# Value beside key and first gate beside first up: two half-K weight chunks of 512 columns in place of two full-K chunks of 256

## The chip, the cores and the metric

The kernel runs on one core of one Trainium2 chip, as one launch. The metric is the device time of that launch in microseconds (us). Three runs of the kernel before took 1324.22 us at the median, from 1323.99 to 1324.46 us.

## What is computed

The reference runs two hybrid layers and then a block of another kind over 256 tokens of width 1024, all in float32. The part that the change touches is, in each of the two layers:

```
h = rms_norm(x, g_mix)
b_a, c_a, x_a, u_p, q, k, v, ga, gp, gt = split(h @ w_in)     # k and v: 256 columns each
...
h2 = rms_norm(x, g_ffn)
gate, up = split(h2 @ w_gu)                                   # 2816 columns each
return x + (silu(gate) * up) @ w_down
```

Of `gate` and `up` only the first 256 columns each ("gate 0" and "up 0") are touched. `v`, `k`, gate 0 and up 0 each are a product of 256 tokens x 1024 with 1024 x 256.

## The kernel before, in words

**Matmuls in three parts.** A float32 operand is taken as a high part (rounded to the matmul's fp32r type) and a low part (what is left). A product is three matmuls: high x high, low x high and high x low. TensorE therefore issues, for each 128 rows of the contraction (a "k tile", eight of them) and each 128 rows of the stationary operand, three matmuls.

**The weight stream.** Weights come as chunks of 128 partitions x 2048 floats (1 MB) in the order of a table, `STREAM`. SyncE loads them into a ring of four slots (L619 to L628), ScalarE rounds each half of a chunk to the high part (`split_high`, L1437), VectorE subtracts to get the low part (`split_low`, L2025), and each half counts a semaphore up (`wh_ready`, `wl_ready`), for which TensorE waits in `high_wait` and `split_wait`. Split chunks live in two slots that alternate (`SLOT`); a split may start when the chunk two places earlier has been read, which the counter `job_done` tells. A few chunks are split early into other memory (`AHEAD`): gate 0 into `feed`, layer 1's value into `v_beside`.

**Jobs.** TensorE goes through `LAYER_JOBS` by hand-written order: value, key, four query jobs, two of key in another layout, the convolution branch, the pool branch, attention, `wo`, then eleven gate and up jobs. Job number k writes PSUM bank k % 4. An ordinary chunk holds all eight k tiles for 256 columns. Most jobs have the weights as the stationary operand and the tokens as the 256 or 512 moving columns (`project` L745, `project_both` L768). Value, key, gate 0 and up 0 are token-major: 128 tokens are stationary and the 256 weight columns move (`project_tokens` L866), 48 matmuls a job. Another token-major form, `project_rows` (L810), takes a chunk of four k tiles with 512 columns; before the change it serves the branch gates, `wa`, `wt` and `wo`.

**The four places.** Layer 0's value and key run at the very start, right after the transposes of the normalised input (L735); TensorE waits there for `h` one k tile at a time (`h_ready`, the low parts written by L2016). The other three places are alike and written in `two_token_jobs` (L927): gate 0 and up 0 of layer 0, value and key of layer 1, gate 0 and up 0 of layer 1. The norm of the second 128 tokens is still under way there, so TensorE first works on tokens 0 to 127 ("tile 0": L921, L925, then L877, L881), transposes tile 1's normalised rows in between (`turn_tile`, L723), and takes tile 1 last. `h` of a tile arrives in halves of four k tiles: the high half from ScalarE (L1486, `tile_high`), the low half from VectorE (`tile_low`, whose instruction has the helper's line L2023, `tile_ready`). VectorE's queue there also holds splits of the next weight chunks, with the same line.

**Behind gate 0 and up 0.** ScalarE takes the tanh of gate 0 (L1578) once its job is done. VectorE multiplies it with gate 0 (`gated`, L2016) and, when up 0 is done, with up 0 (L2016 again, `tok_ready`). TensorE has meanwhile begun gate 1 (L778, L784); after half of it, it waits for `tok_ready` and transposes the product (`turn_pairs`, L941), which VectorE then splits into `feed`.

## Time and profile before

| | |
|---|---|
| median of three runs | 1324.22 us (1323.99 to 1324.46) |
| the profiled execution's own time | 1323.59 us |
| its span, first to last instruction | 1321.8 us |
| TensorE busy | 1298.0 us, 98% of the span, 8000 matmuls |
| VectorE busy | 1045.0 us, 79% |
| ScalarE busy | 702.6 us, 53% |
| mean granted TensorE clock | 0.999 |

The profiled execution is 0.63 us below the median of the runs. Its span lies 1.8 us below its own time. An engine's busy time is the union of its instructions; a matmul row in a timeline gives the start of a group, the time to the modelled end of its last matmul, and the count. The end overlaps the next group, so the rate of a group is read from start to start.

### The profile page before, as it was taken

How to read it: one execution, taken by the hardware profiler on the slowest of the kernel's cores; microseconds unless marked ns; L12 is line 12 of the kernel's file. 1: busy time of each engine (PE TensorE's matmuls, PEld its weight loads, DVE VectorE, ACT ScalarE, POOL GpSimd, SP SyncE). 2: the span in 40 equal slices, each digit the busy share in tenths (PEclk: the TensorE clock that was granted, in tenths of full speed). 3: DMA queues.
4: the chain of work that ended last, by engine and by line, in shares of the span. 5: the costliest groups of instructions: out<-in, count | busy, mean ns of one | idle time of the engine just before them, and what ended most of it. 6: DMA issues, size and time to landing. Idle time of an engine off the chain costs nothing.

```text
span 1321.8 us, 20690 instructions
## 1 busy us (share of the span) xinstructions
PE 1298.0 (98%) x8000; PEld 1145.8 (87%) x8000; DVE 1045.0 (79%) x1734; ACT 702.6 (53%) x1126; POOL 55.4 (4%) x106
## 2 busy tenths in 40 slices
PE   7999999999999999999999999999999999999998
PEld 6999898889888889998897888888879887888887
DVE  4688678876778785887587876788898898698888
ACT  5554545454454454555544463454458567665554
POOL 1111000000000000000000000000010000000000
PEclk9999999999999999999999999999999999999999
DMA  8865445673767754544436755777634514355551
GB/s 280 267 188 188 170 160 210 230 256 125 275 256 287 255 191 163 181 168 160 160 135 219 282 192 193 271 287 286 253 128 144 223 65 160 112 193 190 191 191 64
DMA packets 43003, 262.69 MB, mean 199 GB/s; under 512 B 5645, under 2 KB 6413, under 8 KB 15646
## 3 DMA queue, kind: packets, MB, share of 16 engines
q1 hardware_dynamic: 32688, 227.28, 47.7%
q0 software_dynamic: 10128, 34.06, 8.0%
q8 instruction: 63, 1.03, 0.3%
q14 instruction: 30, 0.25, 0.0%
q10 hardware_dynamic: 94, 0.07, 0.0%
HBM read 259.81 MB, written 1.58 MB: 198 GB/s over the span
## 4 chain that ended last, share of the span: by engine, by line
PE 91%; DVE 6%; ACT 2%; issue 1%; DMA 0%; SPq 0%; DVEq 0%; ACTq 0%
PE psum L778 17%; PE psum L825 15%; PE psum L903 12%; PE psum L758 12%; PE psum L784 9%; PE psum L832 7%; PE psum L764 6%; PE psum L877 2%; DVE split L2023 1%; PE psum L981 1%; PE psum L1118 1%; PE psum L958 1%; PE psum L881 1%; PE psum L970 1%; PE psum L723 1%
## 5 line engine op out<-in xcount | busy, mean ns | idle before, releaser
L2023 DVE TENSOR_TENSOR split<-ring,split 128x1024 fp32r<-128x1024 f32 x406 | 479.4, 1220 | 62.3 <-ACT split L1447 61.0
L1447 ACT CAST split<-ring 128x1024 fp32r<-128x1024 f32 x405 | 405.8, 1051 | 174.1 <-PE psum L903 68.4
L778 PE MATMUL psum<-h,split 128*128 128x512 f32 x960 | 228.9, 390 | 0.0
L778 PEld LDWEIGHTS psum<-h,split 128*128 128x128 f32 x960 | 177.8, 188 | 35.4
L903 PE MATMUL psum<-split,feed 128*128 128x512 f32 x792 | 185.2, 390 | 0.0
L758 PE MATMUL psum<-h,split 128*128 128x256 f32 x1408 | 176.4, 283 | 0.0
L758 PEld LDWEIGHTS psum<-h,split 128*128 128x128 f32 x1408 | 172.2, 192 | 0.2
L903 PEld LDWEIGHTS psum<-split,feed 128*128 128x128 f32 x792 | 146.7, 188 | 29.4 <-DVE split L2023 0.2
L825 PE MATMUL psum<-split,h 128*128 128x512 f32 x608 | 149.8, 393 | 0.1
L825 PEld LDWEIGHTS psum<-split,h 128*128 128x128 f32 x608 | 111.8, 188 | 22.6 <-issue 0.4
L784 PEld LDWEIGHTS psum<-h,split 128*128 128x128 f32 x960 | 123.3, 191 | 4.8
L784 PE MATMUL psum<-h,split 128*128 128x256 f32 x960 | 124.8, 283 | 0.0
L764 PE MATMUL psum<-h,split 128*128 128x256 f32 x704 | 92.1, 283 | 0.1
L764 PEld LDWEIGHTS psum<-h,split 128*128 128x128 f32 x704 | 87.8, 192 | 0.3 <-DVE split L2023 0.3
L1570 ACT COPY arena<-psum 128x512 f32<-128x512 f32 x40 | 23.5, 587 | 114.9 <-PE psum L784 114.9
L832 PE MATMUL psum<-split,h 128*128 128x512 f32 x304 | 78.6, 390 | 0.0
L1537 ACT ACTIVATE arena<-arena,small 128x256 f32<-128x256 f32 x64 | 32.1, 502 | 81.9 <-DVE small L2155 81.9
L825 PE MATMUL psum<-split,feed 128*128 128x512 f32 x304 | 74.8, 392 | 0.3 <-DVE feed L2023 0.3
L832 PEld LDWEIGHTS psum<-split,h 128*128 128x128 f32 x304 | 57.0, 188 | 12.2 <-DVE split L2023 0.2
L825 PEld LDWEIGHTS psum<-split,feed 128*128 128x128 f32 x304 | 56.0, 188 | 11.8 <-DVE feed L2023 0.6
L2353 DVE SCALAR_TENSOR_TENSOR arena<-arena 128x1024 f32<-128x1024 f32 x48 | 58.4, 1217 | 0.0
L2016 DVE SCALAR_TENSOR_TENSOR arena<-arena,prm 128x255 f32<-128x255 f32 (+2 forms) x120 | 52.6, 480 | 3.8 <-ACT arena L1998 2.3
(345 smaller groups left out, 1378.6 us busy)
## 6 DMA issues: line engine op xcount, KB each, us to landing
ring<-stream SPq DMA_DIRECT2D x213, 1024.0 KB, 4.8
arena<-ada POOLq DMA_DIRECT2D x48, 512.0 KB, 5.5
arena<-bias_by_distance POOLq DMA_DIRECT2D x32, 96.0 KB, 5.2
gain<-norm_rows POOLq DMA_DIRECT2D x4, 512.0 KB, 5.5
x<-x_in SPq DMA_DIRECT2D x2, 512.0 KB, 4.5
ring<-stream SPq DMA_DIRECT2D x2, 512.0 KB, 7.5
arena<-norm_rows POOLq DMA_DIRECT2D x2, 512.0 KB, 4.2
gain<-mod_rows POOLq DMA_DIRECT2D x2, 512.0 KB, 4.4
```

The source lines that it names most:

```text
L758: pe.matmul(to[m], w[0][:, at + k, cols[m]], rhs[:, part, at + k, :], start=m == parts[0] and k + part == 0, stop=False)
L764: mm = pe.matmul(to[m], w[1][:, at + k, cols[m]], rhs[:, 0, at + k, :], start=False, stop=m == parts[-1] and k == kts - 1)
L778: pe.matmul(bank[b + m].rearrange("p (a t) -> p a t", a=2), w[0][:, k, m * P:(m + 1) * P], h[:, :, k, :], start=k == 0, stop=False)
L784: mm = pe.matmul(bank[b + m][:, T:2 * T], w[1][:, k, m * P:(m + 1) * P], h[:, 0, k, :], start=False, stop=k == KT - 1)
L825: pe.matmul(bank[banks[i]], lhs[:, part, k0 + k, at], w[0][:, k, :], start=k0 + k + part == 0, stop=False)
L832: mm = pe.matmul(bank[banks[i]], lhs[:, 0, k0 + k, at], w[1][:, k, :], start=False, stop=k0 + k == KT - 1)
L903: mm = pe.matmul(bank[4 + 2 * i + n], feed[:, part, place, at], w[which][:, k, cols], start=j + k + part + which == 0, stop=last and j == ...
L1447: act.copy(split_of(x)[:, 0, n], ring[:, AT[x] % RING, n]).then_inc(wh_ready, 1)
L1537: act.activation(S1[:, i % 2, hh, :], S1[:, i % 2, hh, :], ACT.Exp, scale=-1.0, bias=nm[:, i % 2, hh:hh + 1], accum_out=rs[:, i % 2, hh:hh ...
L2016: return dve.scalar_tensor_tensor(out_, a, s, b, op0, op1)
L2023: return dve.tensor_tensor(out_, value, high.bitcast(F32), ALU.subtract)
L2353: dve.scalar_tensor_tensor(w, w, 0.5, c_row, ALU.mult, ALU.mult, accum_out=mod_l[:, a:a + 1]) \
```

## The change

The chunks "value" and "key" of a layer are laid out anew: the first now holds k tiles 0 to 3 of both, with key's 256 columns behind value's 256, and the second holds k tiles 4 to 7 of both. Gate 0 and up 0 go the same way. The number, size and order of the chunks stay. Bank 0 then holds tile 0's rows of both products and bank 1 tile 1's, where before each bank held one product. TensorE uses `project_rows` at the start of layer 0, and two new helpers in `two_token_jobs`. The readers of the products take their columns from both banks.

```diff
+            def first_rows(c, half, b, t):
+
+                w = [chunk(c, 2 * T, part) for part in range(2)]
+                k0, at = 4 * half, slice(0, P)
                 for part in range(2):
+                    for k in range(4):
+                        if k % 2 == 0 and part == 0:
+                            high_wait(c, k // 2)
+                        if k == 0:
+                            pe.wait_ge((tile_high, tile_ready)[part], 4 * t + half + 1)
+                        pe.matmul(bank[b], h[:, part, k0 + k, at], w[0][:, k, :], start=k0 + k + part == 0, stop=False)
+
+            def first_rows_low(c, half, b):
+
+                w = chunk(c, 2 * T, 1)
+                for k in range(4):
+                    if k % 2 == 0:
+                        split_wait(c, k // 2)
+                    pe.matmul(bank[b], h[:, 0, 4 * half + k, 0:P], w[:, k, :], start=False, stop=half + k == 4)
...
             def two_token_jobs(names, bs, t, turned):
 
                 (l, first), (_, second) = names
-                rows_in_ = tile_rows(t)
-                first_tile_tokens(bs[0], (l, *first), t)
-                project_tokens(bs[1], (l, *second), (0,), range(4))
+                first_rows((l, *first), 0, bs[0], t)
+                first_rows_low((l, *first), 0, bs[0])
+                first_rows((l, *second), 1, bs[0], t)
                 turn_tile(t + 1, 1, turned)
-                project_tokens(bs[1], (l, *second), (0,), range(4, KT))
-                project_tokens(bs[0], (l, *first), (1,), ready=rows_in_).then_inc(job_done, 1)
-                project_tokens(bs[1], (l, *second), (1,)).then_inc(job_done, 1)
+                first_rows_low((l, *second), 1, bs[0])
+                project_rows((l, *first), h, 0, bs, {0: (tile_ready, 4 * t + 3)}, parts=(1,)).then_inc(job_done, 1)
+                project_rows((l, *second), h, 1, bs, {4: (tile_ready, 4 * t + 4)}, parts=(1,)).then_inc(job_done, 1)
...
                     elif name in ("v", "k"):
-                        mm = project_tokens(b, c, ready={(0, k_): (h_ready, k_ + 1) for k_ in range(KT)} if name == "v" else {})
+                        mm = project_rows(c, h, k, (0, 1), {k_: (h_ready, k_ + 1) for k_ in range(KT)})
...
-                    src = halves(k % 4)
+                    src = psum[:, JOB["gate", 0] % 4:JOB["gate", 0] % 4 + 2, 0:T] if (name, j) == ("gate", 0) else halves(k % 4)
...
-                    if (name, j) in ACT_JOBS or name in ("q", "kd") or (name, j) == ("gate", 0):
+                    if (name, j) == ("gate", 0):
+                        act.wait_ge(job_done, l * NJOBS + JOB["up", 0] + 1)
+                    elif name != "v" and ((name, j) in ACT_JOBS or name in ("q", "kd")):
                         act.wait_ge(job_done, l * NJOBS + k + 1)
...
                     elif name == "k":
+                        act.copy(v1, psum[:, 0:NT, 0:T]).then_inc(act_evac, 1)
                         for i in range(NT):
-                            e = act.copy(k_twice[:, i], src[:, i, :].rearrange("p (h d) -> p h d", h=KV1).unsqueeze(2)
+                            e = act.copy(k_twice[:, i], bank[i][:, T:2 * T].rearrange("p (h d) -> p h d", h=KV1).unsqueeze(2)
                                          .broadcast_to([P, KV1, 2, HD]))
                         e.then_inc(act_evac, 1)
...
-                    elif name == "v":
-                        act.copy(v1, src).then_inc(act_evac, 1)
...
+def by_halves(*parts):
+
+    pair = np.concatenate([w[:, c:c + T] for w, c in parts], 1)
+    return list(pair.reshape(2, 4, P, 2 * T).transpose(0, 2, 1, 3).reshape(2, P, CHUNK))
...
+        parts["v"][0], parts["k"][0] = by_halves((w, 5 * D + T), (w, 5 * D))
+        parts["gate"][0], parts["up"][0] = by_halves((a["w_gu"][l], 0), (a["w_gu"][l], FF))
```

TensorE at the start of layer 0, before (the pair of L877 and L881 stands there four times in all; `cst` is the identity of the transposes):

```order
L945 MATMUL psum<-arena,rel_bias_sb 16x512
L735 MATMUL psum<-cst,sig 128x128 x16
L877 MATMUL psum<-split,h 128x256 x16
L881 MATMUL psum<-split,h 128x256 x8
L877 MATMUL psum<-split,h 128x256 x16
L881 MATMUL psum<-split,h 128x256 x8
```

and of the change:

```order
L735 MATMUL psum<-cst,sig 128x128 x16
L825 MATMUL psum<-split,h 128x512 x16
L832 MATMUL psum<-split,h 128x512 x8
L825 MATMUL psum<-split,h 128x512 x16
L832 MATMUL psum<-split,h 128x512 x8
L758 MATMUL psum<-h,split 128x256 x32
```

96 matmuls of 256 columns have become 48 of 512. The first 16 use k tiles 0 to 3 of both token tiles, where before they used all eight k tiles of tile 0.

TensorE at gate 0 and up 0 of layer 0, before:

```order
L921 MATMUL psum<-feed,h 128x256 x16
L925 MATMUL psum<-feed,h 128x256 x8
L877 MATMUL psum<-split,h 128x256 x8
L881 MATMUL psum<-split,h 128x256 x4
L723 MATMUL psum<-cst,sig 128x128 x8
L877 MATMUL psum<-split,h 128x256 x8
L881 MATMUL psum<-split,h 128x256 x4
L877 MATMUL psum<-feed,h 128x256 x16
L881 MATMUL psum<-feed,h 128x256 x8
L877 MATMUL psum<-split,h 128x256 x16
L881 MATMUL psum<-split,h 128x256 x8
```

and of the change (`feed` is the first chunk of the pair, `split` the second):

```order
L917 MATMUL psum<-feed,h 128x512 x8
L925 MATMUL psum<-feed,h 128x512 x4
L917 MATMUL psum<-split,h 128x512 x8
L723 MATMUL psum<-cst,sig 128x128 x8
L925 MATMUL psum<-split,h 128x512 x4
L825 MATMUL psum<-feed,h 128x512 x8
L832 MATMUL psum<-feed,h 128x512 x4
L825 MATMUL psum<-split,h 128x512 x8
L832 MATMUL psum<-split,h 128x512 x4
```

Ahead of the transposes stood 36 matmuls of 256 columns and now stand 20 of 512; between them and tile 1 stood 12 and now stand 4.

## Rows read from the trace of the kernel before

**Rows 1.** The page: busy time by engine, and the chain that ended last
```profile
PE 1298.0 (98%) x8000; PEld 1145.8 (87%) x8000; DVE 1045.0 (79%) x1734; ACT 702.6 (53%) x1126; POOL 55.4 (4%) x106
...
PE 91%; DVE 6%; ACT 2%; issue 1%; DMA 0%; SPq 0%; DVEq 0%; ACTq 0%
```

**Rows 2.** TensorE's timeline at the start: start us, us, line, operands, shape, count
```profile
13.79 2.05 PE L877 MATMUL psum<-split,h 128*128 128x256 f32 x8
...
19.25 2.08 PE L877 MATMUL psum<-split,h 128*128 128x256 f32 x16
...
27.89 4.00 PE L758 MATMUL psum<-h,split 128*128 128x256 f32 x32
```

**Rows 3.** TensorE's timeline in `wo` of layer 0: project_rows with 512 columns
```profile
289.56 3.79 PE L825 MATMUL psum<-split,h 128*128 128x512 f32 x16
293.19 1.98 PE L832 MATMUL psum<-split,h 128*128 128x512 f32 x8
```

**Rows 4.** Weight loads (ns min/median/max) in two windows; busy us by engine, PEclk
```profile
L877 PEld LDWEIGHTS psum<-split,h x1: 330/330/330, 15.2 to 15.2; 128*128 128x128 f32 x1
...
L877 PEld LDWEIGHTS psum<-split,h x2: 187/188/190, 16.8 to 17.0; 128*128 128x128 f32 x2
...
13.70:15.60 1.90, 1.90 (x10) 1.78 (x8) 1.61 (x4) 1.90 (x5) 0.00 (x0) 1.00 1.05 339
```

**Rows 5.** VectorE's timeline at the start: splits (L2023) and low parts of h (L2016)
```profile
15.11 1.23 DVE L2023 TENSOR_TENSOR split<-ring,split 128x1024 fp32r<-128x1024 f32 x1 [0.29 <-ACT split L1447]
16.25 1.65 DVE L2016 SCALAR_TENSOR_TENSOR h<-psum,prm,h 128x256 fp32r<-128x256 f32 x4
17.82 2.35 DVE L2023 TENSOR_TENSOR split<-ring,split 128x1024 fp32r<-128x1024 f32 x2
```

**Rows 6.** TensorE's timeline at gate 0 and up 0 of layer 0
```profile
306.78 2.29 PE L921 MATMUL psum<-feed,h 128*128 128x256 f32 x16
...
311.30 1.04 PE L723 MATMUL psum<-cst,sig 128*128 128x128 f32 x8
...
313.60 2.08 PE L877 MATMUL psum<-feed,h 128*128 128x256 f32 x16
...
319.36 2.00 PE L778 MATMUL psum<-h,split 128*128 128x512 f32 x8
...
322.15 0.60 PE L941 MATMUL psum<-cst,arena 128*128 128x128 f32 x4
```

**Rows 7.** The same place: low halves of h on VectorE, weight loads on TensorE
```profile
307.59 0.68 DVE L2023 TENSOR_TENSOR h<-psum,h 128x512 fp32r<-128x512 f32 x1
...
312.55 1.29 DVE L2023 TENSOR_TENSOR h<-psum,h 128x512 fp32r<-128x512 f32 x2
...
308.32 0.54 PEld L921 LDWEIGHTS psum<-feed,h 128*128 128x128 f32 x4 [0.15 <-DVE h L2023]
```

**Rows 8.** Timelines at value and key of layer 1: TensorE's tile 1, VectorE's low halves
```profile
499.00 2.06 PE L877 MATMUL psum<-v_beside,h 128*128 128x256 f32 x16
...
504.72 4.00 PE L758 MATMUL psum<-h,split 128*128 128x256 f32 x32
...
498.07 1.28 DVE L2023 TENSOR_TENSOR h<-psum,h 128x512 fp32r<-128x512 f32 x2
```

**Rows 9.** Timelines at gate 0 and up 0 of layer 1: tile 1, low halves
```profile
791.98 2.08 PE L877 MATMUL psum<-feed,h 128*128 128x256 f32 x16
...
790.93 1.29 DVE L2023 TENSOR_TENSOR h<-psum,h 128x512 fp32r<-128x512 f32 x2
```

**Rows 10.** ScalarE and VectorE behind gate 0 of layer 0: table load, tanh, product
```profile
313.03 1.28 ACT L1578 ACT_TABLE_LOAD   x1
316.68 0.60 ACT L1578 ACTIVATE sig<-psum 128x512 f32<-128x512 f32 x1 [2.37 <-PE psum L881]
...
317.31 0.69 DVE L2016 SCALAR_TENSOR_TENSOR arena<-sig,psum 128x512 f32<-128x512 f32 x1 [2.33 <-ACT sig L1578]
```

**Rows 11.** Groups of TensorE by line and form, project_rows with weights from `v_beside`
```profile
L825 PE MATMUL psum<-v_beside,h 128*128 128x512 f32 x16 | 4.4, 404 | 0.1
```

More of the change, by code:

```diff
@@ L882, in project_tokens @@
                 return mm
-            def tile_rows(t):
-                return {(i, 4 * a): (tile_ready, 4 * t + 2 * i + a + 1) for i in range(NT) for a in range(2)}
             def down(c, j, parts=(0, 1), ks=range(2), halves_=range(2), weights=(0, 1)):
@@ L909, in down @@
                 return mm
-            def first_tile_tokens(b, c, t):
-                w = [chunk(c, T, part) for part in range(2)]
-                to, at = bank[b][:, 0:T], slice(0, P)
+            def first_rows(c, half, b, t):
+                w = [chunk(c, 2 * T, part) for part in range(2)]
+                k0, at = 4 * half, slice(0, P)
                 for part in range(2):
-                    for k in range(KT):
-                        if k % 4 == 0 and part == 0:
-                            high_wait(c, k // 4)
-                        if k % 4 == 0:
-                            pe.wait_ge((tile_high, tile_ready)[part], 4 * t + k // 4 + 1)
-                        pe.matmul(to, h[:, part, k, at], w[0][:, k, :], start=k + part == 0, stop=False)
-                for k in range(KT):
-                    if k % 4 == 0:
-                        split_wait(c, k // 4)
-                    pe.matmul(to, h[:, 0, k, at], w[1][:, k, :], start=False, stop=k == KT - 1)
+                    for k in range(4):
[4 more added lines that the diff above has]
+                        pe.matmul(bank[b], h[:, part, k0 + k, at], w[0][:, k, :], start=k0 + k + part == 0, stop=False)
@@ L2305, in _ @@
                         i = GATES.index((name, j))
-                        gated(tmp, sig[:, i % 4], src).then_inc(dve_evac, 1)
+                        gated(tmp, sig[:, i % 4], psum[:, k % 4:k % 4 + 2, 0:T]).then_inc(dve_evac, 1)
                     elif name == "gate":
@@ L2313, in _ @@
                         if j == 0:
-                            stt(tmp, tmp, 0.5, src, op1=ALU.mult).then_inc(tok_ready, 1)
+                            stt(tmp, tmp, 0.5, psum[:, k % 4 - 1:k % 4 + 1, T:2 * T], op1=ALU.mult).then_inc(tok_ready, 1)
                             dve.wait_ge(tok_turned, l + 1)
@@ L3005, in side, with side_halves @@
         return by_columns(np.concatenate([w[:, c:c + n] for c, n in cs], 1), 0, T)
-    def by_halves(*cs):
+    def side_halves(*cs):
         a_ = np.concatenate([w[:, c:c + n] for c, n in cs], 1)
@@ L3014, in lay_out_stream @@
     quarters = by_quarters(np.concatenate([w_out[0:HG * P], heads], 0))
-    parts = {"hq": by_columns(w, 0, 512), "hf": by_columns(w, 512, 512), "hi": by_halves((1024, 512)),
-             "hg": by_halves((1536, 512)), "nq": by_halves(*[(2048 + (h // 2 + h % 2 * 4) * HD, HD) for h in range(H2)]),
-             "kk": by_halves((2560, P), (2816, P), (3072, P), (2688, P)),
+    parts = {"hq": by_columns(w, 0, 512), "hf": by_columns(w, 512, 512), "hi": side_halves((1024, 512)),
+             "hg": side_halves((1536, 512)), "nq": side_halves(*[(2048 + (h // 2 + h % 2 * 4) * HD, HD) for h in range(H2)]),
+             "kk": side_halves((2560, P), (2816, P), (3072, P), (2688, P)),
              "vv": side((2944, P), (3200, P)),
```

## The prediction, made before the changed kernel ran

> **What bounds the kernel now.** I read the page first. TensorE is busy for 98% of the span and carries 91% of the chain that ended last; VectorE has 79% of busy time but only 6% of the chain [rows 1]. So a microsecond taken from TensorE's stream at one place is worth a microsecond at the end, as long as VectorE and ScalarE keep delivering in time at that place and just behind it. Two questions follow: how much TensorE time the new shape takes, and whether what it waits for at the four places now comes too late. For the first I read TensorE's timeline, from the start of one group to the start of the next, because a group's own length contains the drain of its last matmul. For the second I read VectorE's and ScalarE's timelines at the same places.
>
> **The rate of each shape.** From 19.25 to 27.89 us stand 72 matmuls of 256 columns (three times 16 and 8), token-major [rows 2]: 8.64 / 72 = 0.120 us each. In `wo`, 16 matmuls of 512 columns, also token-major and through the very function that value and key now use, take 293.19 - 289.56 = 3.63 us [rows 3]: 0.227 us each. Two of the old are replaced by one of the new, so each new matmul saves 0.240 - 0.227 = 0.013 us. A place has 48 new matmuls, so the rate alone gives 0.64 us a place and 2.6 us for the four. The rest of the sum is about waits. All 48 or 96 matmuls lie on TensorE's path; nothing hides them.
>
> The Trainium skill ("TensorE: Matmul & The Clock Gate", section "Back-to-back issue gap") gives the gap between isolated warm matmuls as the columns over 2.4 GHz plus about 2.5 ns. It speaks against much of this term: by that fixed cost one new matmul would save 2.5 ns, an estimate of 0.12 us a place. The rows here have a load before each matmul and show 13 ns, and I take the rows; the case that halving the count of matmuls is worth nothing is rival A.
>
> **Place 1, value and key of layer 0.** Before, TensorE starts at 13.79 us and the queries follow at 27.89 [rows 2]: 14.10 us for 96 matmuls that need 11.52 at the full rate. The excess of 2.58 us has two sources. The matmuls up to 15.5 us run slowly: a load takes 330 ns at 15.2 us and 188 ns at 16.8, and in the stretch from 13.70 to 15.60 eight loads are busy for 1.78 us, 0.222 us each; the granted clock of that stretch reads 1.00, so the slow rate is seen in the durations alone [rows 4]. Then TensorE stands still until about 16.85, since k tile 4 of h is written only in the group that VectorE starts at 16.25 [rows 5].
>
> Now the first 16 matmuls need only k tiles 0 to 3, of both token tiles, and then come 8 with the low weights. At the slow rate a matmul of 512 columns takes 2 x 0.222 = 0.444 us. The third needs the second half of the first chunk's high part; VectorE's low split, released by that half, starts at 15.11 [rows 5], and TensorE comes to it at 13.79 + 4 x 0.444 = 15.57, so it does not wait. When the rate rises is known only to lie between the last slow and the first fast load, 15.55 and 16.85; TensorE has worked since the transposes, and now without the pause. I take the middle, 16.2. By then (16.2 - 13.79) / 0.444 = 5.4 matmuls have run, and 42.6 at 0.227 end at 25.87. The ends: 25.54 if the rate rises at 15.55, 26.18 if at 16.85. The gain is 27.89 - 25.87 = **2.0 us** (1.7 to 2.35).
>
> What could be late: k tiles 4 to 7 are written by 16.25 + 1.65 = 17.9, needed at about 20.4; the low split of the first chunk's second half ends at 16.34, needed after 18.6; both halves of the second chunk's low part end at 20.2, needed at 24 [rows 5]. All are early. The first query chunk's split waits for value's job, which now ends with its own 24 matmuls at about 20.4, five microseconds ahead of use. ScalarE's copy of value moves behind key's job, so three copies stand there together, ahead of the split for the second query chunk; that chunk is used one query job later (5.8 us), so the cover is ample. DMA issues stay where they were: SyncE's and POOL's rows are the same, and the ring's releases come earlier with the splits.
>
> **Place 2, gate 0 and up 0 of layer 0.** TensorE starts at 306.78 [rows 6]. Before, its 13th matmul waits 0.15 us for the low half of k tiles 4 to 7, which VectorE finishes at 307.59 + 0.68 = 308.27; loads resume at 308.32 [rows 7], so a restart takes 0.05. That half is now needed 16 matmuls in, at 310.4, so this wait goes. The transposes follow 20 matmuls: 306.78 + 20 x 0.227 = 311.32, where they stood at 311.30 [rows 6]; tile 1's chain is not moved. Behind them stood 12 matmuls of 256 columns and now stand 4 of 512. With at most 1.04 us for the transposes [rows 6] and 0.91 for the four, TensorE is at tile 1 by 313.1 to 313.3. Its first half of h is ready when the first of VectorE's two low halves ends, 312.55 + 0.69 = 313.24 [rows 7], ahead of which sits a split of the next chunk. So what limits next is `tile_ready` on VectorE: tile 1 starts at 313.30 instead of 313.60. From there 24 matmuls take 5.44 us instead of 319.36 - 313.60 = 5.76 [rows 6], and the place ends at 318.74 to 318.85 with the first matmul's load: gain **0.55 us**. Bounds: 0.32 if tile 1 starts no earlier than before, 0.82 with no wait at all.
>
> **Place 3, value and key of layer 1.** The same with VectorE's low halves from 498.07 [rows 8]: ready at 498.76, start at about 498.85 instead of 499.00, and 5.44 instead of 504.72 - 499.00 = 5.72. Gain **0.43 us** (0.28 to 0.95).
>
> **Place 4, gate 0 and up 0 of layer 1.** Low halves from 790.93, start at 791.68 instead of 791.98 [rows 9], as in place 2: **0.55 us** (0.32 to 0.82).
>
> **Behind gate 0.** Both products now end together, so tanh, product with gate 0 and product with up 0 all start after the pair ends, at E, where before tanh was 2.9 us earlier. TensorE wants the result when half of gate 1 is done, 322.15 - 319.36 = 2.79 us after E [rows 6]. The chain: about 0.25 from the last matmul's start to ScalarE (316.68 against 316.48, where 24 of 48 old matmuls from 313.60 end), 0.60 tanh, 0.03, 0.69, 0.05, 0.69, 0.05 [rows 10] = 2.36. It fits with 0.4 us to spare, so I cost it at nothing; the cover is that half of gate 1, and if the chain grew past 2.79 each extra microsecond would be paid twice, once a layer.
>
> **The sum.** 2.0 + 0.55 + 0.43 + 0.55 = 3.5 us off the span of 1321.8, which gives 1318.3. The profiled execution took 1323.59, 0.63 below the median of the runs; a difference carries over unchanged, so the median becomes 1324.22 - 3.5 = **1320.7 us**. With every bound at its good end the gain is 4.95 (1319.3), at its bad end 2.6 (1321.6). A measurement of this kernel tells about 0.2%, 2.65 us, from no change: the line is at 1321.57.
>
> **Rival A, the shape saves nothing.** If TensorE's time goes by columns alone, a new matmul takes 0.240 us. Place 1 then ends at 16.2 + 42.6 x 0.240 = 26.4 (gain 1.5), and the others gain only the earlier start of tile 1, 0.3, 0.15 and 0.3. Sum 2.2: 1322.0 us. For it: the new stream begins behind transposes and waits, not in a long run as in `wo`. Against: the rate in rows 3 is that of the same function. The skill's fixed cost of 2.5 ns a matmul, in the same section as above, would lead close to this case.
>
> **Rival B, a wait takes the place of the saving behind gate 0.** Before, ScalarE loads the tanh table at 313.03, during its idle time, 3.6 us ahead of the tanh [rows 10]. If with the later wait the load of 1.28 us lands behind it, the chain is 2.36 + 1.28 = 3.64, TensorE stands 0.85 at each of two layers, and 3.5 shrinks to 1.8: 1322.4 us. Against: the load stands ahead of the waiting instruction in both kernels.
>
> **Rival C, slower.** With the weights beside the ring, the profile has a group of project_rows with 512 columns at 4.4 us for 16, 0.275 us each [rows 11]. If the new matmuls ran so at all four places, 192 of them would cost 192 x 0.048 = 9.2 us more than I count: 1329.9. It decides from 3.5 / 192 = 0.018 us above my rate, 0.245 a matmul. Against: that group mixes in starts and waits, and 0.227 is the plain stream.
>
> **How the numbers follow.** My forecast has 0.68, A 0.12, B 0.14, C 0.06. Nearly all of the forecast's span lies below the line of 1321.57; I leave 0.02 of it above, since the bad end touches it. Faster 0.66; within 0.2%: A, B and that rest, 0.28; slower 0.06, which is C. For the range, the forecast and A together hold only just 8 in 10, and the forecast may lie off its own bounds, so I take it from the good end, 1319.3, to B at 1322.4.
>
> **What would show it.** In the profile after: matmuls of L825 and L832 at the start with 0.227 us each from about 16.2, the queries at 25.9 with no idle time before the ninth matmul; a rate of 0.24 speaks for A. At the three other places, tile 1 (L825 behind L723) held by VectorE's low half for some tenths, and the end 0.4 to 0.6 earlier relative to the place's start. L941 without idle time before it; idle time there names B. I would be wrong most where I know least: when the rate rises at place 1, and whether the 2 us gained there stay through the rest of layer 0.

## The result, and the profile after

The changed kernel takes **1320.3 us** at the median of seven runs (1319.18 to 1320.75), the kernel before 1324.22 in the same comparison (seven runs, 1322.95 to 1324.46). The ratio is 0.9968, with a 95% interval from 0.9958 to 0.9979: faster by some 3.9 us. The profiled execution took 1320.34 us with a span of 1318.5, against 1323.59 and 1321.8 before, 3.25 us less.

The page after, busy time and the chain that ended last:

```profile
PE 1296.1 (98%) x7808; PEld 1135.7 (86%) x7808; DVE 1044.4 (79%) x1734; ACT 702.1 (53%) x1126; POOL 55.5 (4%) x106
...
PE 91%; DVE 5%; ACT 2%; issue 1%; DMA 0%; SPq 0%; DVEq 0%; ACTq 0%
```

Beside [rows 1], 192 matmuls are gone and the bound is the same: TensorE carries 91% of the chain. So the gain is read from the start times of TensorE's groups. At the start of layer 0, TensorE's timeline after:

```profile
13.47 4.40 PE L825 MATMUL psum<-split,h 128*128 128x512 f32 x16
17.71 1.98 PE L832 MATMUL psum<-split,h 128*128 128x512 f32 x8
19.52 3.79 PE L825 MATMUL psum<-split,h 128*128 128x512 f32 x16
23.15 1.98 PE L832 MATMUL psum<-split,h 128*128 128x512 f32 x8
24.96 4.00 PE L758 MATMUL psum<-h,split 128*128 128x256 f32 x32
```

The second 24 matmuls take 24.96 - 19.52 = 5.44 us, 0.227 each, as in [rows 3]. The first 16 take 4.24. The weight loads and ScalarE's cast at the same place show what these 4.24 us are made of:

```profile
13.44 0.86 PEld L825 LDWEIGHTS psum<-split,h 128*128 128x128 f32 x4 [0.19 <-issue]
14.81 2.63 PEld L825 LDWEIGHTS psum<-split,h 128*128 128x128 f32 x12 [0.51 <-ACT split L1447]
...
13.70 1.06 ACT L1447 CAST split<-ring 128x1024 fp32r<-128x1024 f32 x1
...
L825 PEld LDWEIGHTS psum<-split,h x5: 186/188/288, 13.4 to 14.8; 128*128 128x128 f32 x5
```

Four loads run, then TensorE stands ahead of its fifth matmul, the first on k tile 2, for 0.51 us until ScalarE has cast the second half of the first chunk (13.70 + 1.06 = 14.76). From about 13.7 a load takes 188 ns, where before it still took 330 at 15.2 [rows 4].

At gate 0 and up 0 of layer 0, TensorE, VectorE's low halves of `h`, and the chain behind gate 0:

```profile
303.83 1.98 PE L917 MATMUL psum<-feed,h 128*128 128x512 f32 x8
...
310.46 2.05 PE L825 MATMUL psum<-feed,h 128*128 128x512 f32 x8
...
315.98 1.98 PE L778 MATMUL psum<-h,split 128*128 128x512 f32 x8
...
318.75 0.60 PE L941 MATMUL psum<-cst,arena 128*128 128x128 f32 x4
...
309.63 1.29 DVE L2024 TENSOR_TENSOR h<-psum,h 128x512 fp32r<-128x512 f32 x2
...
310.10 1.28 ACT L1580 ACT_TABLE_LOAD   x1
316.18 0.60 ACT L1580 ACTIVATE sig<-psum 128x512 f32<-128x512 f32 x1 [4.80 <-PE psum L832]
...
317.62 0.69 DVE L2017 SCALAR_TENSOR_TENSOR arena<-arena,psum 128x512 f32<-128x512 f32 x1
```

Beside [rows 6, 7, 10]: tile 1 (310.46) starts 6.63 us into the place, before 6.82, just behind the first of VectorE's two low halves. The table load ends 4.8 us ahead of the tanh. The second product ends at 318.31 and TensorE comes to it at 318.75, so 0.44 us are spare.

The four places, from the first matmul's start to the next job's (492.01, 785.16 and 797.74 of before are from TensorE's timeline too):

| place | before | after | gain | forecast |
|---|---|---|---|---|
| 1: v, k of layer 0 | 13.79 to 27.89: 14.10 | 13.47 to 24.96: 11.49 | 2.61 | 2.0 |
| 2: gate 0, up 0 of layer 0 | 306.78 to 319.36: 12.58 | 303.83 to 315.98: 12.15 | 0.43 | 0.55 |
| 3: v, k of layer 1 | 492.01 to 504.72: 12.71 | 488.61 to 501.12: 12.51 | 0.20 | 0.43 |
| 4: gate 0, up 0 of layer 1 | 785.16 to 797.74: 12.58 | 781.56 to 793.72: 12.16 | 0.42 | 0.55 |
| sum | | | 3.66 | 3.5 |

Between the places nothing changes: 27.89 to 306.78 are 278.89 us before, 24.96 to 303.83 are 278.87 after. The start also comes 0.32 us earlier, which is not of the change. 3.66 + 0.32 = 3.98, but the span is only 3.3 us shorter. The rest is lost at the entry of block 2, where TensorE waits 1.8 us in both kernels. TensorE and the windows there, before:

```profile
972.64 2.10 PE L825 MATMUL psum<-nq_beside,h 128*128 128x512 f32 x8 [1.80 <-DVE h L2023]
...
986.67 3.84 PE L825 MATMUL psum<-split,h 128*128 128x512 f32 x16
...
974.00:978.00 4.00, 3.63 (x17) 2.37 (x16) 3.42 (x11) 2.02 (x5) 0.67 (x3) 1.00 0.02 4
```

and after:

```profile
968.59 3.06 PE L825 MATMUL psum<-nq_beside,h 128*128 128x512 f32 x8 [1.78 <-DVE h L2024]
...
983.35 3.80 PE L825 MATMUL psum<-split,h 128*128 128x512 f32 x16
...
966.00:970.00 4.00, 2.21 (x9) 1.54 (x8) 3.90 (x9) 2.88 (x10) 0.89 (x2) 0.93 0.01 2
970.00:974.00 4.00, 4.00 (x13) 3.13 (x13) 2.88 (x11) 1.97 (x5) 0.90 (x3) 0.65 0.00 0
```

The third number from the end of a window is the granted clock. After the wait it is 0.65 on average over four microseconds, before 1.00. The lead of the changed kernel falls from 972.64 - 968.59 = 4.05 us to 986.67 - 983.35 = 3.32: 0.73 us. That closes the account, 3.98 - 0.73 = 3.25. Whether the change causes this fall, or an execution has it by chance, one pair of profiles does not tell; the experiments return to it.

### The profile page after: what moved, and what is told of

Its sections match the earlier page's. It is cut to its first block, busy times and chain, and to the rows that moved or that the text cites. A ratio compares the mean times of both kernels' runs of the same rounds, so it can differ in the third digit from the quotient of the medians.

```text
span 1318.5 us, 20308 instructions
## 1 busy us (share of the span) xinstructions
PE 1296.1 (98%) x7808; PEld 1135.7 (86%) x7808; DVE 1044.4 (79%) x1734; ACT 702.1 (53%) x1126; POOL 55.5 (4%) x106
## 4 chain that ended last, share of the span: by engine, by line
PE 91%; DVE 5%; ACT 2%; issue 1%; DMA 0%; SPq 0%; DVEq 0%; ACTq 0%
PE psum L778 17%; PE psum L825 16%; PE psum L899 12%; PE psum L758 12%; PE psum L784 9%; PE psum L832 8%; PE psum L764 6%; DVE split L2024 1%; PE psum L981 1%; PE psum L1118 1%; PE psum L958 1%; PE psum L970 1%; PE psum L917 1%; PE psum L723 1%; DVE arena L2223 1%
## 5 line engine op out<-in xcount | busy, mean ns | idle before, releaser
L825 PE MATMUL psum<-split,h 128*128 128x512 f32 x664 | 163.8, 393 | 0.2
L825 PEld LDWEIGHTS psum<-split,h 128*128 128x128 f32 x664 | 122.2, 188 | 25.4 <-issue 0.6
L832 PE MATMUL psum<-split,h 128*128 128x512 f32 x332 | 85.8, 390 | 0.0
L832 PEld LDWEIGHTS psum<-split,h 128*128 128x128 f32 x332 | 62.2, 188 | 13.3 <-DVE split L2024 0.2
```

What stands on the lines that cost most here:

```text
L825: pe.matmul(bank[banks[i]], lhs[:, part, k0 + k, at], w[0][:, k, :], start=k0 + k + part == 0, stop=False)
L832: mm = pe.matmul(bank[banks[i]], lhs[:, 0, k0 + k, at], w[1][:, k, :], start=False, stop=k0 + k == KT - 1)
```

## The experiments

Theory: the start gains by the order of its work (k tiles 0 to 3 of both token tiles first, so that TensorE has no pause) and by the rate of 0.227; the other places gain by rate and an earlier tile 1, held by VectorE's low half. Rivals: the shape gives nothing; the start's gain is only its order; what is left at the start is the wait for the cast, or the late rise of the rate.

In four comparisons, each with its own runs of the kernel before (medians 1322.92, 1324.17, 1324.22 and 1324.46), twelve kernels ran. Starts and ends of places are read from their profiles.

### One part alone

`start_only_b` has the new form only for value and key of layer 0, `rest_only_b` only at the other three places. The layout of the chunks shows which places each takes; first `start_only_b` against the kernel before, then `rest_only_b` against the changed one (their readers follow suit and are left out):

```diff
...
+        if l == 0:
+            parts["v"][0], parts["k"][0] = by_halves((w, 5 * D + T), (w, 5 * D))
...
```

```diff
...
-        parts["v"][0], parts["k"][0] = by_halves((w, 5 * D + T), (w, 5 * D))
+        if l:
+            parts["v"][0], parts["k"][0] = by_halves((w, 5 * D + T), (w, 5 * D))
         parts["gate"][0], parts["up"][0] = by_halves((a["w_gu"][l], 0), (a["w_gu"][l], FF))
...
```

> Only layer 0's value and key at the start take the new form; the three other places stay as before. Theory (two thirds of the gain are made at the start, where the new order of k tiles takes away the wait for h): the start lasts 11.4 to 12.1 us from the first matmul of value to the first of the queries, where before it lasted 14.10, the other places last what they lasted before (12.58, 12.71, 12.58), and the time is 2.0 to 2.7 us below the kernel before. Rival (the gain is the rate of the shape, the same at each of the four places): 0.9 us below the kernel before, a start of about 13.2 us.

1320.65 us, ratio 0.9982 (0.9973 to 0.9991), 2.27 us off. In its profile the place takes 24.17 - 12.68 = 11.49 us, as in the changed kernel; the other places take 12.57, 12.72 and 12.58 as before.

> The complement: the start as before, the new form at the three other places. Theory: these places last 12.15, 12.5 and 12.15 us as in the changed kernel, 1.05 us less in all, so the time is about 1.0 us below the kernel before, which the timing can hardly tell from no change. Rival (the same gain at each of the four places): 2.6 to 2.9 us below.

1322.82 us, ratio 0.9998 (0.9989 to 1.0007). The places take 12.20, 12.50 and 12.16, together 1.01 us less than before, so the gain is in the profile; the time does not resolve it (the interval goes down to -1.5 us). Its start, in the old form, took 15.46 us (28.24 - 12.78) instead of 14.10, and the reason is visible in TensorE's timeline and windows:

```profile
12.78 1.59 PE L877 MATMUL psum<-split,h 128*128 128x256 f32 x8
15.87 1.89 PE L877 MATMUL psum<-split,h 128*128 128x256 f32 x8 [1.50 <-DVE h L2020]
17.55 1.91 PE L881 MATMUL psum<-split,h 128*128 128x256 f32 x8
...
17.00:18.00 1.00, 1.00 (x7) 1.00 (x7) 1.00 (x2) 0.42 (x1) 0.00 (x0) 0.50 0.62 193
18.00:19.00 1.00, 1.00 (x6) 1.00 (x6) 1.00 (x2) 0.00 (x0) 0.40 (x1) 0.50 0.29 102
19.00:20.00 1.00, 1.00 (x7) 1.00 (x6) 0.17 (x1) 0.00 (x0) 1.00 (x3) 0.50 0.19 76
```

Behind a wait of 1.50 us the granted clock is 0.50, the lower of its two levels (1.2 of 2.4 GHz), for three microseconds, and eight matmuls (L881) take 1.7 us instead of 0.96. In the first profile of the kernel before, the wait was 1.04 us and the clock stayed at 1.00:

```profile
16.88 1.59 PE L877 MATMUL psum<-split,h 128*128 128x256 f32 x8 [1.04 <-DVE h L2016]
```

The matmuls behind the wait start 3.09 us after the first matmul of the place in both (15.87 - 12.78 and 16.88 - 13.79), so `h` is no later in `rest_only_b`. TensorE only came to it sooner: the first eight matmuls took 1.59 us there and 2.05 in the first profile [rows 2], and the median of their weight loads is 189 ns there and 330 here. So this is an execution in which the rate rose earlier.

### The order without the shape

`start_order_b` is the kernel before with its chunks of 256 columns, but value and key each take k tiles 0 to 3 of both token tiles first:

```diff
+            def tokens_by_halves(b, c, ready):
...
+                for half in range(2):
+                    ks = range(4 * half, 4 * half + 4)
+                    for m in range(2):
...
-                        mm = project_tokens(b, c, ready={(0, k_): (h_ready, k_ + 1) for k_ in range(KT)} if name == "v" else {})
+                        mm = tokens_by_halves(b, c, {k_: (h_ready, k_ + 1) for k_ in range(KT)} if name == "v" else {})
```

> The kernel before with its chunks, its 256 columns and its count of matmuls; only layer 0's value and key take k tiles 0 to 3 of both token tiles first (high parts, then low), and then k tiles 4 to 7. Theory (order): the wait for k tile 4 goes without any wide matmul, 96 matmuls at 0.120 us make 11.5 us, and the start lasts 11.6 to 12.9 us, depending on when TensorE's rate rises; the time is 1.2 to 2.5 us below the kernel before. Rival (the wide shape makes the gain): the start stays at 13.5 us or more, and the time within 0.6 us of the kernel before.

1321.49 us, ratio 0.9986 (0.9977 to 0.9995), 1.43 us off. The start takes 24.75 - 12.56 = 12.19 us. Counted from the first profile of the kernel before, the order alone gives 1.91 of the 2.61. The shape is read against `start_only_b`, whose start takes 0.70 less and whose first loads take 188 ns at the median as here. In both, the second half of the place runs without a wait: 48 matmuls of 256 columns take 24.75 - 18.99 = 5.76 us, 24 of 512 take 24.17 - 18.73 = 5.44. That is 0.32 for half the place, so 0.64 of the 0.70 is the rate if the first half gains as much; the rest lies in the first half, which takes longer than the rate asks in both (18.99 - 12.56 = 6.43 and 18.73 - 12.68 = 6.05). One profile stands for each. The Trainium skill ("TensorE: Matmul & The Clock Gate", section "Back-to-back issue gap") gives the gap between isolated matmuls at the higher clock as the columns over 2.4 GHz plus about 2.5 ns; by that rule the shape would give 0.12 us here, an estimate, and the trace, where each matmul has its own load, does not agree: one of 512 columns costs 13 ns less than two of 256.

### What is left at the start

`cast_early_b` moves ScalarE's cast of the second half of the first chunk ahead of the high parts of `h`, against the 0.51 us:

```diff
+                    split_high((0, "v", 0), (1,))
                     act.wait_ge(first_tables, 32)
                     high_part(0, 0, g_mix, kts=range(0, 4))
-                    split_high((0, "v", 0), (1,))
```

> The changed kernel with ScalarE's cast of the second half of the first chunk ahead of the first four high parts of h, in ScalarE's idle time, in place of behind them. Theory (in the changed kernel the third matmul waits 0.5 us for this cast, since TensorE's rate had risen by then): that wait goes and the start lasts 10.9 to 11.1 us in place of 11.49, if the rate rises as early as in the changed kernel's profile. Rival 1: the chunk's second half lands later than 12.3 us, so that the cast holds up h, and the start is longer. Rival 2: h itself, one k tile in 0.41 us against 0.45 us of matmuls, is next in line and the gain is under 0.2 us.

The start takes 23.93 - 12.75 = 11.18 us, 0.31 less than the 11.49, and the loads run through without a wait (the matmul that waited is the fifth):

```profile
12.72 3.69 PEld L825 LDWEIGHTS psum<-split,h 128*128 128x128 f32 x16 [0.19 <-issue]
```

The first loads, up to 13.5 us, still take up to 322 ns, so the first 16 matmuls need 3.93 us and not 3.63, and the start is a little longer than the 10.9 to 11.1 expected. The time, 1319.44 us with a ratio of 0.9971 (0.996 to 0.9982), does not tell it from the changed kernel.

`after_again` is the changed kernel once more, beside the next three.

> The changed kernel once more, beside the others of this call. Theory: the start lasts 10.9 to 12.0 us, depending on how early TensorE's rate rises, the three other places 12.15, 12.5 and 12.15 again; the time is 2.6 to 3.9 us below the kernel before on the same chip, and near the sum of what the start alone and the rest alone gave (2.3 and 0.1, or 1.05 by the places' own spans).

1320.65 us, ratio 0.9973 (0.9963 to 0.9984). Its profile has places 2 to 4 as before (12.17, 12.50, 12.20), but a start of 25.80 - 13.69 = 12.11 us, 0.1 beyond the expected: the first 16 matmuls took 4.86.

```profile
L825 PEld LDWEIGHTS psum<-split,h x4: 288/334/338, 13.7 to 14.7; 128*128 128x128 f32 x4
L825 PEld LDWEIGHTS psum<-split,h x4: 238/334/334, 14.7 to 16.0; 128*128 128x128 f32 x4
L825 PEld LDWEIGHTS psum<-split,h x6: 187/188/238, 16.0 to 17.2; 128*128 128x128 f32 x6
```

Here the loads fall to 188 ns only from about 16, where the first profile has them from 13.7. So the moment differs between executions of one and the same kernel, and there is no 0.5 us for the cast: at the low rate TensorE comes too late to wait for it. The same page of the Trainium skill, in the section "What's actually happening", says that the number of slow matmuls at a kernel's start differs from run to run; the trace agrees: the first eight loads take 238 to 338 ns here, and in the first profile of the changed kernel the median of the first five is already 188.

`warm` lets TensorE multiply zeros in its idle time ahead of the transposes at the start (2 matmuls of 512 columns and 6 of 128, whose result nothing reads):

```diff
+            pe.wait_ge(x_ready, 4)
+            for _ in range(2):
+                pe.matmul(bank[7], padded[:, 0, 0:P], padded.rearrange("p a b -> p (a b)")[:, 0:512], start=True, stop=True)
...
+            for _ in range(6):
+                pe.matmul(bank[7][:, 0:P], padded[:, 0, 0:P], padded[:, 1, 0:P], start=True, stop=True)
```

> The changed kernel with matmuls on zeros in TensorE's idle time at the very start (two of 512 columns ahead of the bias product, six of 128 behind it, in a bank that is overwritten later; they add nothing to the output). Theory (the transposes and the first matmuls run slowly because TensorE has hardly worked till then): weight loads of the transposes take 140 ns in place of 230, the first query job begins 1 to 2 us earlier after the program's start, and the time falls by as much. Rival 1: the added matmuls, themselves slow, hold up the bias product or the transposes, and the start comes later. Rival 2: the transposes are paced by VectorE's scaled rows, so that only the matmuls behind them gain, under 0.5 us.

1318.52 us, ratio 0.9958 (0.9945 to 0.9972), 2.1 us below the changed kernel beside it; the intervals of the two overlap, with five runs against eight. The transposes and the first matmuls:

```profile
10.25 2.12 PE L735 MATMUL psum<-cst,sig 128*128 128x128 f32 x16
13.11 4.16 PE L825 MATMUL psum<-split,h 128*128 128x512 f32 x16 [0.75 <-DVE h L2022]
...
24.37 4.00 PE L758 MATMUL psum<-h,split 128*128 128x256 f32 x32
```

The transposes take 2.12 us instead of 3.64 in `after_again`, and TensorE then waits for VectorE's low part of `h` and for the cast. From the first transpose to the queries are 24.37 - 10.25 = 14.12 us, against 14.96 in the first profile of the changed kernel (10.00 to 24.96) and 15.57 in `after_again` (10.23 to 25.80). So 0.8 to 1.5 us of the start are seen in the profile.

### Tile 1 and the chain behind gate 0

`tile1_high` begins tile 1 with its high part of `h` at places 2 to 4 (the order of `first_rows`: four matmuls with the high part of `h`, then four with the low), so that the low half is needed 4 matmuls later. The two helpers take the tile's number for it; the calls:

```diff
...
-                project_rows((l, *first), h, 0, bs, {0: (tile_ready, 4 * t + 3)}, parts=(1,)).then_inc(job_done, 1)
-                project_rows((l, *second), h, 1, bs, {4: (tile_ready, 4 * t + 4)}, parts=(1,)).then_inc(job_done, 1)
+                first_rows((l, *first), 0, bs[1], t, 1)
+                first_rows_low((l, *first), 0, bs[1], 1).then_inc(job_done, 1)
+                first_rows((l, *second), 1, bs[1], t, 1)
+                first_rows_low((l, *second), 1, bs[1], 1).then_inc(job_done, 1)
...
```

> The changed kernel, with tile 1 taken as tile 0 is at the three places: first the matmuls that need only the high half of h, then those with the low half, in place of alternating from the first. Theory (tile 1 starts 0.3 us late since it waits for the low half, which VectorE writes behind ScalarE's high half; the high half is there in time): the wait goes, the places with gate 0 last 11.8 to 11.9 us in place of 12.15, that with value and key 12.2 in place of 12.5, in all 0.8 to 1.0 us below the changed kernel. Rival (ScalarE's high half, or TensorE's restart behind the transposes, is just as late): less than 0.1 us a place.

1319.45 us, ratio 0.9962 (0.9949 to 0.9976), 1.2 below the changed kernel beside it, with overlapping intervals. Tile 1 follows without a gap:

```profile
309.56 1.17 PE L925 MATMUL psum<-split,h 128*128 128x512 f32 x4
310.57 2.00 PE L917 MATMUL psum<-feed,h 128*128 128x512 f32 x8
```

Places 2 and 4 take 11.81 each and place 3 12.30: 0.36, 0.39 and 0.20 less than in `after_again`, 0.95 in all. So the low half did hold tile 1 at all three. At place 3 something else stays, in the changed kernel as here; its weight loads after the change:

```profile
494.06 0.30 PEld L925 LDWEIGHTS psum<-split,h 128*128 128x128 f32 x2
494.81 0.30 PEld L925 LDWEIGHTS psum<-split,h 128*128 128x128 f32 x2 [0.45 <-DVE split L2024]
```

TensorE waits 0.45 us for the low split of the second chunk's second half, since the four low matmuls of tile 0 now stand right behind the transposes.

`tanh_twice` adds one tanh, into a scratch tile, ahead of the one of gate 0:

```diff
+                        if j == 0:
+                            act.activation(stage, src, ACT.Tanh, scale=0.5)
```

> The changed kernel with one more tanh on ScalarE ahead of gate 0's tanh in each layer, written to a scratch tile, so that the chain behind gate 0 is longer by one tanh of 0.60 us. Nothing is left out. Theory: the chain has 0.44 us to spare in the changed kernel's profile (VectorE's product ends at 318.31, its first use by TensorE stands at 318.75), so TensorE now shows an idle time of 0.1 to 0.2 us before the first transposes of gate 0 in both layers (L942), and the time grows by 0.2 to 0.4 us. Rival: the transposes wait for something else by then or the spare time is larger, and no idle time shows.

TensorE behind gate 1's first half, and VectorE's last product:

```profile
318.64 1.11 PE L784 MATMUL psum<-h,split 128*128 128x256 f32 x8
319.69 0.65 PE L941 MATMUL psum<-cst,arena 128*128 128x128 f32 x4
...
318.95 0.69 DVE L2019 SCALAR_TENSOR_TENSOR arena<-arena,psum 128x512 f32<-128x512 f32 x1
```

The second tanh starts 0.49 us after the first. The product now ends at 319.64, TensorE follows at 319.69, and 1.05 us lie between the two groups of TensorE where 0.95 lay (317.80 to 318.75). In layer 1 it is 1.05 too (796.54 to 797.59). So 0.10 us a layer is paid once 0.49 is added, and the spare time is about 0.4. One run, 1320.81 us, says nothing of a tenth.

### The granted clock behind waits

`filler` puts 12 transposes that nothing reads into TensorE's wait at the entry of block 2, on the changed kernel; `before_filler` does so on the kernel before:

```diff
+            for i in range(12):
+                pe.transpose(bank[2][:, i % 4 * P:(i % 4 + 1) * P], xs[:, 0, i % 4 * P:(i % 4 + 1) * P], ident)
             project_rows((L, "nq", 0), h, 0, (0, 1), kt_rows(0), parts=(0,))
```

> The changed kernel with twelve more transposes of rows that are already turned, into a bank not in use, in the 1.8 us in which TensorE stands still at the entry of the second block (they add nothing to the output). Theory (in the profile of the changed kernel the granted clock falls to 0.50 for a while right after this standstill, which costs 0.7 us): no fall in the profile there, the stretch from the first matmul with nq_beside to the first of L758 behind it lasts 24.9 us as in the kernel before (25.66 in the changed one), and the median is 0.3 to 0.7 us below the changed kernel of the same call. Rival (the fall has another cause): a fall in the profile all the same, and a median within 0.2 us.

1319.65 us, ratio 0.9966 (0.9954 to 0.9978). TensorE's wait is 0.48 instead of 1.8 us, and five of its six runs have a mean clock of 1.000 (the sixth 0.999), where `after_again` has 0.998 four times and 0.999 four times. The 1.0 us between the two medians is not shown to come from it: neither profile has a fall there, and their spans differ by the start (24.75 against 25.80).

> The kernel before, with the same 12 transposes ahead of the first query matmuls of block 2, and nothing else. Nothing is left out; the transposes write a bank that is not read before it is written anew. Theory: the spread between runs of the kernel before (1321.85 to 1324.42, falling with the mean granted clock from 0.998 to 0.999) comes from the same standstill of TensorE at the entry of block 2, though its one profile shows a clock of 1.00 there. Then the runs here read 1.0 or 0.999, and the median falls by 0.7 to 1.3 us against the kernel before. Rival: the kernel before loses its clock elsewhere, at its start above all, where TensorE stands still for more than a microsecond: then the clocks still read 0.998 and 0.999 and the median stays within 0.3 us.

1324.11 us, ratio 0.9997 (0.9988 to 1.0007): nothing, as the rival said. The clocks still read 0.998 in nine of eleven runs, and the profile shows where:

```profile
16.74 1.92 PE L877 MATMUL psum<-split,h 128*128 128x256 f32 x8 [1.50 <-DVE h L2018]
...
17.00:18.00 1.00, 1.00 (x6) 0.97 (x6) 1.00 (x3) 1.00 (x2) 0.00 (x0) 0.60 1.34 231
18.00:19.00 1.00, 1.00 (x7) 1.00 (x6) 1.00 (x2) 0.30 (x1) 0.00 (x0) 0.50 0.67 236
```

It is the start again, 29.01 - 13.65 = 15.36 us of it, and again an execution with an early rise: the first eight matmuls take 1.59 us, the median of their loads is 189 ns, and the ninth starts 16.74 - 13.65 = 3.09 us after the first. The theory that the kernel before loses its clock at block 2 is not borne out.

`before_two_fillers` keeps these transposes and adds 6 zero matmuls in that wait of value's job at the start:

```diff
+                        if c == (0, "v", 0) and (m, k) == (0, 4):
+                            for _ in range(6):
+                                pe.matmul(bank[3][:, 0:P], padded[:, 0, 0:P], padded[:, 1, 0:P], start=True, stop=True)
                         if (m, k) in ready:
```

> The kernel before, with the 12 transposes at the entry of block 2 and, new, 6 zero matmuls of 128 columns in TensorE's wait for k tile 4 of h inside value's job of layer 0. Nothing is left out; the zero matmuls write a bank that is written anew before it is read. Theory: two of the three profiles in which value and key of layer 0 have the old form show a granted clock of 0.50 for some 3 us behind that wait (1.5 us there, the start 15.36 and 15.46 us long), the third does not (1.04 us, 14.10), and none of the ten with the new order does; so the old form falls in more than half of its executions, and the change's gain is about 2.6 us where it does not and 3.9 where it does. With TensorE at work in the wait the fall stays out: the granted clock reads 1.0 at the start, value and key take at most 14.1 us, and the median falls by 0.8 to 1.3 us against the kernel before. Rival: the fall is not tied to the standstill; then the clocks read 0.998 as before, and the median stays within 0.3 us or rises by what the matmuls delay.

The clocks followed the theory: 1.000 six times and 0.999 five times in eleven runs, against 0.998 in ten of the fifteen of the kernel before. The span followed it too: 1321.7 us at the median of the eleven runs against 1322.7, 1.0 less, within the 0.8 to 1.3 of the theory. The time did not: 1324.02 us, ratio 0.9997 (0.9988 to 1.0006), 0.44 off. What parts the two lies outside the span, ahead of the first instruction or behind the last: a run's time is 1.74 to 1.85 us longer than its span in every run of every other kernel, and here 1.77 to 3.02, 2.52 at the median. So the span lost about what the fall costs, and outside it some 0.7 us came on top that no other kernel has; what they are stays open.

The profile itself does not show the fall kept out:

```profile
13.42 2.04 PE L880 MATMUL psum<-split,h 128*128 128x256 f32 x8
```

The first eight matmuls take 2.04 us as in the first profile of the kernel before, so the rate rose late here, and the start of 27.52 - 13.42 = 14.10 us at a clock of 1.00 is what that profile has without the zero matmuls.

### All four edits

`all_four` is the changed kernel with the edits of `cast_early_b`, `warm`, `tile1_high` and `filler`.

> The changed kernel with all four edits at once: the cast of chunk half 2 ahead of the high parts, zero matmuls in TensorE's idle time at the start, tile 1 begun with its high part at the three later places, and 12 transposes in the standstill at the entry of block 2. Nothing is left out; the added matmuls and transposes write banks that nothing reads before they are written anew. If the four act at places of their own, their differences add in the profile: against the changed kernel's first profile the start gives 0.3 from the cast and about 0.6 from the earlier rise of the rate, places 2 to 4 give 0.35 + 0.2 + 0.35, the entry of block 2 keeps the 0.7 that it lost. Sum 2.5 us, and the median comes to about 1318.0 at a granted clock of 1.0. Rival: cast and zero matmuls act on the same wait at the start, so that one of the two is worth nothing, and the entry is released by VectorE in any case: then the median is that of the zero matmuls alone, 1318.5, or more.

1318.27 us (1316.98 to 1318.92), ratio 0.9954 (0.9941 to 0.9968): the lowest of all, 6 us below the kernel before, but its interval overlaps that of `warm`. The places 2 to 4 take 11.81, 12.30 and 11.80, the clock reads 1.00 throughout, and the wait behind the transposes, 0.75 in `warm`, is 0.19. But the queries start at 25.06: in this execution the transposes took 3.27 us, not 2.12, so the zero matmuls did not bring the higher rate forward each time.

## Why the prediction came out as it did

The forecast, 1320.7 us, lies 0.4 from the result, and its sum of 3.5 from the 3.66 of the profile. Two errors of opposite sign are in it, +0.6 at place 1 and -0.5 at the others, and that they nearly cancel is luck.

**The rate** was right. 0.227 us stands wherever the new form runs on without a wait from `split` or `feed`, and against the order alone the second half of the start shows it. With the weights in `v_beside`, at place 3, it is 0.232 (1.86 us for the first eight). Rival A, 0.240, is out.

**Place 1 was sized too small**, 2.0 against 2.61, and one of its steps failed. The moment at which the rate rises was taken as one value, 16.2, the middle between two loads of the old kernel; it differs between executions. In `after_again` it is about 16, and the place takes 12.11 us, the 12.08 of the prediction. The rate rises late in the first profile of the kernel before as well, so late against late the gain is 14.10 - 12.11 = 1.99, the forecast. In the first profile after, the rise is at 13.7. Then TensorE needs the second half of the first chunk at about 14.4, and not at 15.57. There the step "so it does not wait" fails: it waits 0.51 us for ScalarE's cast. The prediction had checked this half's low split, and had placed the need for the high part by the slow rate alone. Without that wait the place would have gained up to 2.9 (`cast_early_b`).

What the old start costs at an early rise is a third part, which the one profile of before couldn't show. `rest_only_b` and `before_filler` show it: TensorE comes sooner to a k tile 4 of `h` that is no earlier, waits 1.50 us, finds the granted clock at 0.50 behind it, and the start takes 15.46 and 15.36 us. Early against early the gain of the place is 3.9 us; the 2.61 of the table sets a late execution of before beside an early one of after. None of the ten profiles with the new order has a wait that long there, or a fall. The runs of the kernel before fit this: in each of the four comparisons those with a clock of 0.998, 41 of 72 in all, are 1.1 to 1.5 us longer at the median than the others. The prediction let a difference carry over unchanged from an execution to the median, which was an assumption; it fits to 0.6 us here (3.25 in the profiles, 3.9 in the medians), and the profile of before, a cheap execution, is off in that direction. How often each kernel has which start is not measured, so the 0.6 is not accounted for in full.

**Places 2 to 4 were sized too large**, 1.53 against 1.05. The mechanism is right, since `tile1_high` removes the hold by VectorE's low half and gets 0.36, 0.20 and 0.39. Two sizes were off. The restart behind the low half takes 310.46 - 310.32 = 0.14 us, not 0.05, and the low half comes 0.03 later into the place (6.49 after 6.46), which makes the earlier start of tile 1 worth 0.19 instead of 0.30. The 24 matmuls after it take 5.52 instead of 5.44, as the first eight behind a restart need 1.90 and not 1.81. At place 3 a wait of 0.45 us for a low split was not looked for: tile 1 starts 6.90 us into the place, before 6.99, and its 24 matmuls take 5.61.

**The chain behind gate 0** was right, with 0.44 us to spare for the 0.4 of the forecast, and `tanh_twice` finds its edge there. The table load stays ahead of the wait; rival B is out. Rival C, 0.275 a matmul at all four places, is out: 24 matmuls of tile 1 take 5.52 to 5.61 us, 0.230 to 0.234 each.

**What stays** of the start's gain: all of it to the end of layer 1. The 0.73 us at block 2 were not foreseen. Three of the ten profiles without the transposes there show a granted clock below 1 behind that wait, and seven do not, though the wait is 1.78 to 1.80 us in all ten. One of the three is `rest_only_b`, in which the start keeps the old form, so the new start is not needed for it. Whether the new form of places 2 to 4 has a part in it is not shown: all three falls are among the seven profiles that have it, none among the three that do not.

## What to carry to other kernels

Read the start of a kernel from several executions, and set like beside like: the moment at which TensorE's rate rises moved by some two microseconds here, and whether a producer is early, and how long an old wait lasts, depends on it, so each wait has to be tried at either rate. When a reorder takes a pause out of TensorE's stream, price the pause and the granted clock behind it, and look whether its old length was the same in each profile. A matmul of 512 columns with its own weight load cost 0.227 us here where two of 256 cost 0.240; a restart behind VectorE's semaphore took 0.14 us, and the first eight matmuls behind it 1.90 us instead of 1.81.

## What the hardware showed

Waits of TensorE of 1.5 us (start) and 1.8 us (block 2) were followed in some executions by a granted clock of 0.50 for about three microseconds, and in others, of the same kernel or with the same wait, by 1.00: `tanh_twice` waited 1.79 us at block 2 and its clock stayed at 1.00. At the start, a wait of 1.04 us was not followed by a fall, two of 1.50 us were. The wait at the start was longer where the rate had risen earlier, since TensorE then reached it sooner: 1.59 us for the first eight matmuls instead of 2.05. In the four profiles with transposes in the wait at block 2 the clock reads 1.00 there, as it does in seven of ten without; the zero matmuls at the old start came with 1.000 or 0.999 in all eleven runs. In the first profile of the changed kernel, a group behind such a fall shows the price: the eight matmuls at 968.59 took until 971.45, 2.86 us instead of 1.94 in `tanh_twice` (969.76 to 971.70).
